# Both feed-forward layers of a hybrid encoder block by one level of Strassen's algorithm

## The diff under test

Both layers are computed by one level of Strassen's algorithm (Winograd's form): each matrix is cut into 2 x 2 blocks, and seven products of sums of blocks stand for eight. For x the blocks are halves of the features by halves of the tokens; for w1 and w3 halves of the features by halves of the inner dimension; for w2 halves of the inner dimension by halves of the output.

*Stage one.* For each of 11 pairs of inner tiles (one from either half), `group` runs 14 products of 12 matmuls: P1, P2, P5, P6, P7, P4, P3, each for w1 (side 0, banks 0 to 3) and w3 (side 1, banks 4 to 7). The seven factors from x (B11, B21, T1, T2, T3, T4, B22), high and low, are made once and stay resident. Since the halves of the tokens are mixed, x is normalised fully first (`input_norm`), and written over h. VectorE makes four sums of weight blocks for each side (`weight_sum`), ScalarE rounds every factor of weights (512 columns), and GpSimd makes only the low parts. Two products are also copied out of PSUM by ScalarE (`keep`), VectorE adds partial sums into PSUM (`after_p6`, `after_p7`) and further products accumulate onto them. Silu is applied from PSUM. The hidden tiles and their sums (seven tiles of 128 x 512 for a pair) are stored to DRAM.

*Stage two.* Four stages over the stored tiles, 11 steps each: two products at a time in eight banks in stages 0, 1 and 2, one in stage 3. A step loads its weight blocks and hidden tiles (`load_step_w`, `load_step_x`), ScalarE rounds both (`produce`), VectorE makes the weight sums and the low parts of the hidden tiles. Kept products and h, reloaded from its source, lie where resident factors of stage one were.

All large tiles are now placed by hand in overlapping ranges, h is spilled and reloaded, and where both halves of the tokens follow each other around FFN 2 the second half leads. The diff, cut to its core:

```diff
+P1, P2, P5, P6, P7, P4, P3 = range(7)
+FACTOR = (B11, B21, T1, T2, T3, T4, B22)
+BANK = (0, 0, 2, 1, 3, 3, 2)
+AHEAD = 6
...
-                p1(0, first=True)
-                p1(1, second=True)
-                p2(0, 0, tile_no(1, 4), 1)
-                with pe.Fori(1, FFG // 2) as c:
...
+                def product(i, p, first=False):
+                    pos, side = divmod(p, 2)
+                    bank = ps[:, 4 * side + BANK[pos], :]
+                    pe.wait_ge(s.wl_done, s.n.wl_done + PRODUCTS * i + p + 1)
...
+                    elif pos == P2:
+                        pe.wait_ge(s.kept, s.n.kept + 4 * i + side + 1)
+                    elif pos == P4:
+                        pe.wait_ge(s.sums_done, s.n.sums_done + 8 * i + 4 + 2 * side + 1)
...
+                    for k in range(4):
+                        if first and side == 0:
+                            pe.wait_ge(s.xl_done, s.n.xl_done + 4 * MADE.index(factor) + k + 1)
+                        rows = slice(k * P, (k + 1) * P)
+                        last = triple(bank, wsH[:, p % SLOTS, rows], wsL[:, p % SLOTS, rows],
+                                      xcH[:, factor, k, :], xcL[:, factor, k, :],
...
+                def step(j):
+                    st, k = divmod(j, PAIRS)
+                    for q, n in enumerate(step_products(j)):
+                        pe.wait_ge(s.wl_done, s.n.wl_done + PHASE1 + n + 1)
+                        pe.wait_ge(s.x2l_done, s.n.x2l_done + n + 1)
+                        for m in range(4):
+                            if k == 0:
+                                bank_ready(st, q, m)
...
+            def weight_low(s, n, slot, source):
+                pool.wait_ge(s.wh_done, s.n.wh_done + n + 1)
+                nc.gpsimd.tensor_tensor(wsL[:, slot, :], source, wsH[:, slot, :].bitcast(F32), ALU.subtract
+                                        ).then_inc(s.wl_done, 1)
...
+            def produce(s, n):
...
+                act.wait_ge(s.prod_done, s.n.prod_done + PHASE1 - AHEAD + n)
...
+                A(wsH[:, n % SLOTS, :], weight_source2(n), ACT.Copy).then_inc(s.wh_done, 1)
+                if q == 0:
+                    act.wait_ge(s.xr_in[j % 4], s.n.xr_in + 16 * (j // 4 + 1))
+                A(x2H[:, n % XSLOTS, :], xr[j % 4][:, q, :], ACT.Copy).then_inc(s.x2h_done, 1)
...
+            def first_group(s, nm, wcol, done):
+                inverse(nm, half_tokens(1), 2)
+                done()
+                weight_sums(s, 0, P5)
+                for k in range(4):
+                    input_norm(s, wcol, 0, 1, k)
+                    factor_sum(s, T1, k)
+                weight_sums(s, 0, P7)
+                weight_sums(s, 0, P6)
+                factor_lows(s, T1)
+                for k in range(4):
+                    input_norm(s, wcol, 1, 1, k)
+                    factor_sum(s, T3, k)
+                factor_lows(s, B22)
+                for k in range(4):
+                    factor_sum(s, T2, k)
+                factor_lows(s, T2)
+                weight_sums(s, 0, P3)
+                factor_lows(s, T3)
+                for side in range(2):
+                    after_p6(s, 0, side)
+                for k in range(4):
+                    factor_sum(s, T4, k)
+                factor_lows(s, T4)
+                group(s, 0, 0, begin=1)
...
+            def after_p7(s, i, side):
+                b = 4 * side
+                dve.wait_ge(s.prod_done, s.n.prod_done + PRODUCTS * i + 8 + side + 1)
+                dve.wait_ge(s.kept, s.n.kept + 4 * i + 2 + side + 1)
+                V.tensor_tensor(ps[:, b + 3, :], ps[:, b + 3, :], u2[:, side, :], ALU.add
+                                ).then_inc(s.sums_done, 1)
...
+            def group(s, i, par, begin=0, last=False):
+                if begin == 0:
+                    hidden(s, i - 1, 1 - par, 3)
+                    hidden_sums(s, i - 1, 1 - par)
+                    weight_sums(s, i, P3)
+                hidden(s, i, par, 0)
+                if begin == 0:
+                    for side in range(2):
+                        after_p6(s, i, side)
+                after_p7(s, i, 0)
+                if not last:
+                    weight_sums(s, i + 1, P5)
+                after_p7(s, i, 1)
...
+                hidden(s, i, par, 1)
+                if not last:
+                    weight_sums(s, i + 1, P7)
+                    weight_sums(s, i + 1, P6)
...
+                hidden(s, i, par, 2)
...
+            def ffn(s):
...
+                for j in range(3, STEPS2):
+                    if j + 1 < STEPS2:
+                        step_sums(s, j + 1)
+                    for n in step_products(j):
+                        step_low(s, n)
+                    if j == 23:
+                        stage1_end(s)
+                    if 24 <= j < 34:
+                        stage2_sum(s, 2 * (j - 24))
+                        stage2_sum(s, 2 * (j - 24) + 1)
```

More of the change, by code:

```diff
@@ L206, in sem, with place @@
             return ctx.enter_context(nc.semaphore(name))
[L209 to L213 removed]
+        def place(name, shape, dt, at):
+            with ExitStack() as scope:
+                if at:
+                    sb(f"gap_{name}", [P, at // 4], scope=scope)
+                return sb(name, shape, dt, scope)
         smallt = sb("smallt", [P, SMALLC])
@@ L848, in gate_high, with ffn @@
+            def ffn(s):
+                rest_of_first_group(s)
+                group(s, 1)
+                with act.Fori(1, PAIRS // 2) as c:
+                    for par in range(2):
+                        group(s, 2 * c + par)
+                group(s, PAIRS - 1, last=True)
+                for n in range(5, 7 * PAIRS):
+                    produce(s, n)
+                    if n == 25:
+                        keep_stage0(s)
             def gate_high(s, hp, half, n_before):
@@ L1029, in _ @@
-            act.wait_ge(w_used, N_F2)
-            for f in range(KT):
-                high(norm3, f, 1, 2)
-            roots(norm3)
-            ffn(f2, N_F2)
+                if (f, t) == (KT - 1, LEAD):
+                    for n in range(2):
+                        round_weight(f2, 0, n)
+            for k in (2, 3):
+                round_factor(f2, B11, k)
+            round_factors(f2, B21)
+            keep(f2, 0, 0)
+            root(norm3, half_tokens(1), 2)
+            keep(f2, 0, 1)
@@ L1052, in _ @@
-            root(norm4, 1)
+            for f in range(KT):
+                act.wait_ge(f2.h_acc, f2.n.h_acc + 24 + 2 * (f % 4) + f // 4 + 1)
+                count = square(norm4, count, f, 0)
+            for f in range(4, KT):
+                count = square(norm4, count, f, 1, 4)
+            root(norm4, 0, 1)
+            act.wait_ge(norm4.sum_done, norm4.n.sum_done + KT - 1 + 3)
+            for f in range(4):
+                act.wait_ge(f2.h_acc, f2.n.h_acc + 32 + f + 1)
+                A(last_square(f), h[:, f, tok(1)], ACT.Square).then_inc(norm4.sq_done, 1)
@@ new lines, in _ @@
+            count = 0
+            for f in range(KT):
+                count = add_square(norm4, f, count, f, 0)
+            for f in range(4, KT):
+                count = add_square(norm4, KT + f - 4, count, f, 1, 4)
+            inverse(norm4, 0)
+            for f in range(3):
+                output(0, f)
+            stage3_end(f2)
+            for f in range(3, POOL_LAST[0]):
+                output(0, f)
+            inverse(norm4, 1)
+            for f in range(POOL_LAST[0]):
+                output(1, f)
```

1197 lines of the change are left out of this document (787 added, 410 removed).

## The program it belongs to

```python
def _swiglu(x, w1, w3, w2):
    return (jax.nn.silu(x @ w1) * (x @ w3)) @ w2
...
h = h + 0.5 * _swiglu(_rmsnorm(h, norm_ffn1[l]), ffn1_w1[l], ffn1_w3[l], ffn1_w2[l])
u = _rmsnorm(h, norm_mix[l])
# retention branch, gated linear attention branch, gated merge
...
h = h + merged @ w_out[l]
h = h + 0.5 * _swiglu(_rmsnorm(h, norm_ffn2[l]), ffn2_w1[l], ffn2_w3[l], ffn2_w2[l])
return _rmsnorm(h, norm_final)
```

## Where the time went without the edit

| | |
|---|---|
| median of 3 runs | 2709.99 us (2706.57 to 2711.14) |
| span of the profiled execution | 2706.2 us |
| TensorE | 2633.0 us busy (97%), 11868 matmuls |
| VectorE, ScalarE, GpSimd | 1500.7, 447.2, 1006.2 us busy |
| moved by DMA | 144.63 MB, 53 GB/s on the mean |

### One profiled run, no edit

The page is one execution under the profiler, slowest core; times in us unless marked ns, Lnnn a source line. Parts: engine busy times, 40 slices in busy tenths (PEclk is TensorE's granted clock), DMA queues, the critical chain, the costliest instruction groups (busy, mean ns, idle before and its releaser), DMA issues.

```text
span 2706.2 us, 32063 instructions
## 1 busy us (share of the span) xinstructions
PE 2633.0 (97%) x11868; PEld 2160.7 (80%) x11868; DVE 1500.7 (55%) x2077; ACT 447.2 (17%) x750; POOL 1006.2 (37%) x455
## 2 busy tenths in 40 slices
PE   8999999999999999999899999999999999999996
PEld 6888888888778888878778787887888888888885
DVE  7444444444676555454878777755454444444446
ACT  4000000000211211112232322212210000000002
POOL 3444443444423333334222223234443444434443
PEclk9999999999999999999999999999999999999998
DMA  5111111111221111112101101141111111111111
GB/s 177 47 47 47 47 49 52 47 47 47 78 71 39 39 39 39 39 62 101 30 27 32 39 31 31 39 152 58 55 47 47 47 47 47 47 53 48 47 39 62
DMA packets 42928, 144.63 MB, mean 53 GB/s; under 512 B 4736, under 2 KB 4864, under 8 KB 42720
## 3 DMA queue, kind: packets, MB, share of 16 engines
q1 hardware_dynamic: 36160, 124.93, 14.6%
q10 hardware_dynamic: 6688, 18.63, 1.8%
HBM read 130.96 MB, written 12.58 MB: 53 GB/s over the span
## 4 chain that ended last, share of the span: by engine, by line
PE 88%; DVE 9%; issue 2%; ACT 0%; DVEq 0%; DMA 0%; ACTq 0%
PE ps L409 28%; PE ps L407 27%; PE ps L408 27%; DVE ee L1485 2%; PE ps L687 1%; DVE ssum L1082 1%; DVE uL L1070 1%; DVE qE L1462 1%; PE ps L708 1%; PE ps L712 1%; PE ps L715 1%; PE ps L527 1%; DVE rinv L1088 0%; DVE h L1683 0%; PE ps L680 0%
## 5 line engine op out<-in xcount | busy, mean ns | idle before, releaser
L407 PE MATMUL ps<-uH,wH 128*128 128x512 f32 x2560 | 1020.6, 399 | 19.4 <-DVE uL L1070 9.1
L369 POOL TENSOR_TENSOR wH<-raw,one 128x1024 fp32r<-128x1024 f32 x220 | 421.5, 1916 | 1654.0 <-PE ps L409 1640.1
L409 PE MATMUL ps<-uH,wL 128*128 128x512 f32 x2560 | 1003.8, 392 | 0.0
L408 PE MATMUL ps<-uL,wH 128*128 128x512 f32 x2560 | 1003.6, 392 | 0.0
L407 PEld LDWEIGHTS ps<-uH,wH 128*128 128x128 f32 x2560 | 484.3, 189 | 120.7 <-issue 16.9
L372 POOL TENSOR_TENSOR wL<-raw,wH 128x1024 fp32r<-128x1024 f32 x220 | 569.9, 2591 | 17.3
L409 PEld LDWEIGHTS ps<-uH,wL 128*128 128x128 f32 x2560 | 484.2, 189 | 103.3
L408 PEld LDWEIGHTS ps<-uL,wH 128*128 128x128 f32 x2560 | 484.5, 189 | 98.9 <-issue 0.7
L1147 DVE SCALAR_TENSOR_TENSOR h<-ps,h 128x512 f32<-128x512 f32 x320 | 219.3, 690 | 195.1 <-PE ps L409 195.1
L409 PE MATMUL ps<-hidH,wL 128*128 128x512 f32 x704 | 281.0, 399 | 0.0
L408 PE MATMUL ps<-hidL,wH 128*128 128x512 f32 x704 | 277.8, 395 | 0.0
(11 more groups left out here) (155 smaller groups left out, 2091.1 us busy)
## 6 DMA issues: line engine op xcount, KB each, us to landing
raw<-wts SPq DMA_DIRECT2D x221, 512.0 KB, 3.5
h_spill<-h ACTq DMA_DIRECT2D x2, 2048.0 KB, 7.2
y_spill<-y ACTq DMA_DIRECT2D x8, 512.0 KB, 2.6
vtok<-y_spill ACTq DMA_DIRECT2D x8, 512.0 KB, 4.5
h<-h_spill ACTq DMA_DIRECT2D x8, 512.0 KB, 6.9
yT<-h SPq DMA_DIRECT2D x10, 256.0 KB, 2.1
h<-xT SPq DMA_DIRECT2D x2, 1024.0 KB, 10.3
h<-xT SPq DMA_DIRECT2D x7, 256.0 KB, 6.4
```

Of the source, the lines that this page charges most:

```text
L369: nc.gpsimd.tensor_tensor(wH[slot][:], raw[s][:], one[:].to_broadcast([P, D]), ALU.mult).then_inc(w_high, 1)
L407: mm(bank, wh, xh, start=start, stop=False)
L408: mm(bank, wh, xl, start=False, stop=False)
L409: return mm(bank, wl, xh, start=False, stop=stop)
```

## Measured

New time over old: 0.9567, so faster.

The changed kernel takes **2592.9 us** (median of 4 runs, 2588.33 to 2594.22) where the one before takes 2709.59 (4 runs): a ratio of 0.9567, 95% interval 0.9555 to 0.9578. That is 117 us less, where 85 were forecast; 2592.9 is inside the range of 2592 to 2675, at its very edge: the same kernel run again (e9) took 2590.9, which is outside. The profiled execution has a span of 2589.8 us, 116.4 less than before.

The account below looks back on a forecast made before the run. The prediction took TensorE, busy 97% of the span, as the bound. Its terms, -181 + 48 + 35 + 0 + 4 + 5 + 2 + 1.5 = -85.5, took the 2706.2 us span to 2620.7, forecast as 2625 us (range 2592 to 2675).

Parts of the forecast that it names:

- The matmuls, -181: Both layers: fewer matmuls, 725.4 us before and 634.8 after, at 0.227 us (first stage) and 0.233 (second); -181 us for two layers.
- FFN 1's opening, +48: Start of FFN 1: normalising first and VectorE's chain make TensorE lose 60 us, against 12 before; +48 us.
- FFN 2's opening, +35: Start of FFN 2: the same work, partly under the last output tile; +35 us (22 to 50).
- A steady group, 0: Stage one after the opening: VectorE and GpSimd keep up with 38 us of TensorE; 0, a late weight sum 1 us a group.
- The second matrix, +4: Stage two: VectorE just keeps up, 5.4 us against TensorE's 5.6 a step; +4 us for both layers (0 to 50).
- the hand-overs, +5: PSUM bank hand-overs between stages of the second matrix, three a layer at about 1 us each; +5 us.
- Seam, +2: FFN 1 to retention: TensorE waits 3 to 4 us for the mean, replacing present gaps; +2 us (-3 to +10).
- Tail, +1.5: After the last FFN matmul: a reciprocal moves under matmuls, three outputs precede the last h updates; +1.5 us (-3 to +5).
- (1) VectorE and GpSimd exclude each other: Second matrix, stages 1 and 2 at VectorE's pace, 6.7 us a step; about +30, 2655 us; chance 0.14.
- (2) Cheaper openings: Both openings: VectorE operations at 0.60 us and GpSimd hitting gaps; -27, 2598 us; chance 0.10.
- (3) Late loads: Second matrix, stages 0 and 1: only 210 GB/s, stage 1 at 7.5 us a step; +42, 2667 us; chance 0.06.
- (4) Every two-input operation at 2.31 us: Second matrix: VectorE's two-input operations cost 2.31 us, stages 1 and 2 11.5 us a step; +277, 2902 us; chance 0.06.

Follow-up runs that it names:

- e9: The changed kernel as it is, run once more on the same chip as e10: 2590.9 us, ratio 0.9558.
- e1: Changed kernel with every weight tile and what lies above it 32 bytes higher in SBUF: 2641.6 us.
- e2: Kernel before the change with an unused 32-byte tile ahead of h, shifting its data 32 bytes higher: 2706.7 us, ratio 0.9989.
- e5: Kernel before the change with an unused 1440-byte tile ahead of h, shifting its data higher: 2693.7 us against 2707.8, ratio 0.9949.
- e6: Changed kernel with the weight tiles and what lies above them 256 bytes higher: 2591.9 us.
- e7: Changed kernel with both reciprocals, 16 input scalings and six group 0 weight sums in each opening cut to one column (values differ): 2567.5 us.
- e11: Changed kernel with two more weight sums (those of P7) ahead of VectorE's sum for P4's second side: 2605.4 us.
- e3: Changed kernel in which GpSimd makes each low weight part of the second matrix twice: 2723.3 us.
- e4: Changed kernel with P3 ahead of P4 in every group and both sums behind P7 done earlier: 2586.6 us, ratio to before 0.9544.
- e8: As e4, with P4's weight parts rounded between the copies of P7, ahead of T4, in the openings: 2580.4 us, ratio 0.9532.
- e10: As e8, with P3's weight parts rounded only after the four low parts of T3 in the openings: 2580.2 us, ratio 0.9518.

## Review

### Why the prediction was right, and where it was off

Faster was right, and so was the mechanism: matmuls saved, less what VectorE's chain costs in the two openings. The size was 31 us short, since nearly every term erred to the same side, and that the time still lies in the range is luck in part: 0.9 us of room, and e9 lies outside. One reading was loose and bore on nothing: the earlier trace rows has an 8 in the last slice of the clock, not full clock in every one. By the prediction's steps:

- **The matmuls, -181**: off by -13, the largest part. The step that failed is "I keep the split, as the shapes and the three-matmul pattern stay". All new matmuls run at 0.2267 us; the 0.2333 of the earlier trace rows came from where hidH lay, 608 bytes over a multiple of 2048 behind the weights (shown by e1, e2, e5, e6). My bound for this, "11 more" if all ran at 0.227, had the right size for the wrong reason. The change moved every tile, and I took the middle, "where only its tiles lie" changed, to be untouched for the same reason. There no difference shows: 1209.0 us both times, though the 896 matmuls with the tiles `ogH` and `ogL` went from a median of 0.232 us apart to 0.227, some 4 us, no more than single traces of this stretch differ.
- **FFN 1's opening, +48**: right. The first product began at 21.5 (19 forecast), group 0 ended at 97.4 (98.5). The late start did not matter, since the chain met again at the second reciprocal, begun at 35.1 and over at 38.4 (39.5 forecast). In e7 one sees what else that point waits for.
- **FFN 2's opening, +35**: group 0 ended 78.0 us after the start of the last output tile (80 forecast), so 2 less.
- **A steady group, 0**: right; the sum was ready 1.74 us after P7 ends (2.0 forecast). The price given for one late weight sum, 1 us a group, was too high: in e11 two cost 0.39.
- **The second matrix, +4, and the hand-overs, +5**: 2.0 and 2.2 us were lost between the end of group 0 and the last matmul of a layer, 4 in all, not 9. The steps were right (5.33 against 5.4). Of the three hand-overs of the banks, priced at 1 us each, only the one into stage 3 costs anything, 0.8 us in each layer; it is the one that the prediction had said waits for VectorE. The other two show no gap.
- **Seam, +2**: -1.9. **Tail, +1.5**: +0.9. The rest of the difference, some 5 us, is in the sum for before: its matmuls took about 2.5 us a layer more than 3168 at the two rates.

The rivals. (1) VectorE and GpSimd exclude each other: true as a mechanism (e3), wrong in its price. In after GpSimd asks only twice a step, so only two of five operations pay, which is how the forecast had counted it with the pair of 1.73 us. The 6.7 us of the rival added four hand-overs, for which the measured 5.33 us leaves no room. (2) Cheaper openings: 3 us cheaper, not 27. The time of 2598 that it gives is near the measured one, but by another way. (3) Late loads: true in small. In stage 0 VectorE stood 7.3 us for one load, its lead sank to 0.1 us and TensorE lost 1.1 us in FFN 1; in stage 1 the lead grew. (4) Every two-input operation at 2.31 us: measured 1.12. e3 shows how near that was. With two more GpSimd operations a step the same operations take 1.6 to 1.8 us, and the kernel is slower than before; the break-even that was forecast, 1.5 us an operation, fits.

### What to carry to other kernels

Where both engines work out of SBUF, count operations of VectorE and GpSimd in pairs (1.7 us here), and no more pairs than the one that asks less often has operations. Count for both engines: in stage 0 of e3 it was GpSimd that fell behind. VectorE's operations with an operand in PSUM took no longer beside GpSimd here. If two stretches of the same matmul have different spacings, find out why before carrying one over: here it was the distance of the tiles, and worth 14 us in a kernel that otherwise stayed as it was. When a fixed order leaves the engine waiting for one operand, look for a product whose operands are all there: P3 ahead of P4, with its weights in time, gave 10 to 12 us in two layers.

### What the runs showed of the hardware that I had not expected

- Matmuls of 128x512 start 0.2267 us apart when the tiles of data and weights begin a multiple of 256 bytes apart in SBUF (tried: multiples of 2048, and 256 over one), and 0.2333, 3% more, when they lie 32, 608 or 640 bytes over a multiple of 2048. A shift of 32 bytes cost 49 us in 2593.
- VectorE and GpSimd, both with two operands in SBUF and both with work in hand, take turns one for one, 1.7 us a pair (e3), so that GpSimd's operation of 1.29 us grows too.
- From the last matmul of FFN 1 to the first of FFN 2, where after, e4, e8, e9 and e10 hold the same instructions, the profiled executions took 1212.5, 1213.7, 1213.9, 1212.4 and 1209.6 us. A difference of 4 us between two single traces says nothing of an edit elsewhere.
